# Six PSUM banks for the first input projections of a Hymba-style encoder layer, their first weights split earlier and by another engine

## The chip, the cores and the metric

The kernel runs as one program on all 8 cores of one Trainium2 chip. The time is that of the slowest core, in device microseconds (us). Every core computes its own slice of tokens; the cores don't exchange data.

## The reference

One encoder layer is applied to two sequences (a prompt of 256 and a sample of 1024 tokens, width 1024, 16 learned tokens ahead of each):

```python
h = h + FFN_RES * swiglu(rmsnorm(h, ffn1_norm), ffn1_w_gate, ffn1_w_up, ffn1_w_down)
h = h + token_mixing(rmsnorm(h, mix_norm), w_in, lb, hg_norm, conv_w, conv_b, conv_ln_g, conv_ln_b, w_out)
h = h + FFN_RES * swiglu(rmsnorm(h, ffn2_norm), ffn2_w_gate, ffn2_w_up, ffn2_w_down)
return rmsnorm(h, final_norm)[:, N_META:]
```

Inside `token_mixing` one projection `z = u @ w_in` feeds two halves: four heads of a gated linear recurrence that runs in both directions (query q, forget gates f and b, value v, output gate g), and a conv module (a times sigmoid of c, a depthwise conv of 31 taps, layernorm, swish). Both halves go through `w_out`.

## The kernel before

**Stages.** Each core keeps 1040 tokens for the first FFN and 192 of them ("own") for the outputs. The first FFN uses one level of Strassen-like sums; its last part multiplies by the down weights (line 937, 45 "down units" u, the last three for the last output tile). Then comes the mixing, then the second FFN on the own tokens.

**Precision.** Every fp32 matmul is three fp32r matmuls: high weight times high input, high times low, low times high. So each 128 x 1024 block of weights, a unit, is first split: ScalarE rounds it to `S_HIGH` (`high(n)`, line 1403), then VectorE (`low(n)`, line 2054) or GpSimd (`low(n)`, line 797) subtracts to make `S_LOW`. `POOL_UNITS` says whose low parts GpSimd makes: units 0 to 2, and from unit 20 on. `split_done(n)` is what TensorE waits for.

**Units of the mixing.** 0 to 19 are the own projections: q f b, q f b, four pairs a c, q f b, q f b. 20 to 35 are, for each of four heads, the value unit (`project_big`, line 982, in four parts q) and three group units (`project_group`, line 997); 36 to 39 are the g units. A unit sits in one of four slots (`slot_of`), and SyncE reloads a slot (line 683) when TensorE is done with the unit in it, so unit n+4 is loaded after unit n.

**Order.** The list `PLAN` is walked by TensorE, ScalarE and VectorE, each doing its own part of each entry, in order; semaphores tie them together. At `("own", n)`:

- TensorE (`project_own`, line 968) does 24 matmuls into one of two small banks, after `small_free` says that the own projection two before it has been taken.
- VectorE first finishes n-1 (`finish_own`, lines 2080 to 2091), then takes n out of PSUM (`take_own`, lines 2065 to 2069), then does `low(n + 2)`; at units 14 to 19 also three conv taps (line 2192).
- ScalarE does the sigmoid of n (`act_own`, line 1427, and 1429 for f and b) once n is taken, then `high(n + 3)`.

`("row_sums", 0)` (line 842) sums squares over channels for the RMS norm; ScalarE's `roots(1)` and VectorE's `inverse_and_diagonals(1)` turn them into a diagonal; `("spread_r", 0)` (lines 852, 854) spreads it over the partitions, and `r_back` (line 1675) copies it to `R`, which every `take_own` needs.

**Around it.** At the end of the first FFN `into_mixing(u)` squares rows, and makes rows of the mixing's input: high by ScalarE (`mix_input`, line 1183), low by VectorE (`low_part`, line 1682). The last row needs the last down tile, which VectorE takes at line 1930. After unit 19 VectorE makes `BF`, `BB`, `KS` (lines 2225 to 2227); `("rec", 0)` on TensorE (lines 1048, 1050) needs KS. Each later `rec` doubles the length over which the own tokens' recurrence is merged (`merge`, line 1498; `raise_level`, lines 2139, 2140). `act_gates` (lines 1437 to 1440) makes a head's gates, `decayed_keys` (lines 2114 to 2117) scans them, `keep_turned` and `keep_state` (lines 1461 to 1481) copy transposed tiles and states out of the small banks.

Of the kernel before, what the change touches and what calls it, by code (L numbers as in the profile page):

```python
# [100 lines left out]
TAPS_AT = [(10, 10, 12)] * 3 + [(10, 0, 0)]  # L101
PLAN = [("own", 0), ("row_sums", 0), ("own", 1), ("spread_r", 0)] + [("own", n) for n in range(2, len(FIRST_UNITS))]
for _i, _v in enumerate(VALUE):
    PLAN += [("big", (_v, 0)), ("big", (_v, 1))] + [("keys", _i - 1)] * (_i > 0) + [("own_v", _v)] + BETWEEN[3 * _i]
    PLAN += [("taps", TAPS_AT[_i][0]), ("big", (_v, 2)), ("big", (_v, 3)), ("taps", TAPS_AT[_i][1]), ("group", _v + 1)] + BETWEEN[3 * _i + 1]
    PLAN += [("turn", LAST[_i - 1])] * (_i > 0) + [("group", _v + 2), ("turn", _v), ("group", _v + 3), ("taps", TAPS_AT[_i][2])]
    PLAN += [("state", _i - 1)] * (_i > 0) + [("turn_last", _v)] + BETWEEN[3 * _i + 2]
# [21 lines left out]

POOL_UNITS = list(range(3)) + list(range(BIG[0], NUNITS))  # L130

# [70 lines left out]
SUM_BLOCKS = range(3, NF - 2)  # L202
STARTS = [DOWN_UNITS.index((j, (0, 1), F_GROUPS[0])) for j in range(NDOWN)]
INTO_SUMS = {34: (0, 1), 37: (2, 3), 40: (4, 5), 43: (6,)}
INTO_INPUT = {37: (0, 1), 38: (2, 3), 43: (4, 5), 44: (6,)}
# [87 lines left out]
def encoder(nc, x_ring, x_t, consts_d, ffn1_w_gate, ffn1_w_up, ffn1_w_down,  # L293
# [3 lines left out]
    with ctx:  # L297
# [287 lines left out]

        def small_bank(piece):
            return SMALL_BANK[SMALL_AT[piece] % 2]

# [4 lines left out]
        def taken(n):  # L593

            return 2 * UNITS[n][1] + (1 if UNITS[n][0] == "v" else 2)
# [96 lines left out]
        def _(pool):  # L692
# [105 lines left out]

            low(0)
            low(1)  # L800

            pool.wait_ge(down_taken, NTILE - DH)
            pool.wait_ge(step_done, NSTEP)
            pool.dma_start(MS[:], masks_d).then_inc(masks_loaded, 16)
            pool.tensor_copy(HO[:], H[:, :, 0:KEEP]).then_inc(own_placed, 1)
            low(2)
            pool.wait_ge(xh_ready, KD)
            pool.wait_ge(xl_ready, KD)
            pool.wait_ge(own_placed, 1)
            pool.dma_start(before_cols[:], before_d).then_inc(before_loaded, 16)  # L810
            for part, x in enumerate((XH, XL)):
# [3 lines left out]
            ins.then_inc(own_placed, 1)  # L815
            for n in POOL_UNITS[3:]:
                low(n)

        @block.tensor
        def _(pe):  # L820
# [130 lines left out]
            def small_piece_of(piece):  # L951
                if SMALL_AT[piece] >= 2:
                    pe.wait_ge(small_free[SMALL_AT[piece] % 2], SMALL_AT[piece] // 2)
                return small_bank(piece)
# [16 lines left out]
            def project_big(n, q):  # L971

                i = UNITS[n][1]
                if q == 0:
                    pe.wait_ge(*split_done(n))
                    if i:
                        pe.wait_ge(big_taken, taken(VALUE[i - 1]))
                for k in range(BIG_ROWS[q], BIG_ROWS[q + 1]):
                    for p, (w, low) in enumerate(parts(n)):
                        for h in range(2):  # L980
                            a = OWN + h * FH
                            mm = nc.tensor.matmul(PAIR[0][:, h, 0:FH], w[:, k * P:(k + 1) * P], (XL if low else XH)[:, input_row(k), a:a + FH],  # L982
                                                  start=k == p == 0, stop=k == KD - 1 and p == 2)
                if q == len(BIG_ROWS) - 2:
                    mm.then_inc(big_full, 1)

            def project_group(n):

                kind, i = UNITS[n]
                g = int(kind) - 1  # L990
                a, b = GROUPS[g]
                pe.wait_ge(*split_done(n))
                if g == 0 and i:
                    pe.wait_ge(big_taken, taken(LAST[i - 1]))
                for k in range(KD):
                    for p, (w, low) in enumerate(parts(n)):
                        mm = nc.tensor.matmul(GROUP_BANK[g], w[:, k * P:(k + 1) * P], (XL if low else XH)[:, input_row(k), OWN + a:OWN + b],  # L997
                                              start=k == p == 0 and g < 2, stop=k == KD - 1 and p == 2, skip_group_check=g > 0)
                mm.then_inc(big_full, 1)
# [73 lines left out]
            def output(ds, ks):  # L1073

                pe.wait_ge(big_taken, 2 * HEADS)
                for d in ds:
                    pe.wait_ge(*split_done(N_OUT + d))
# [94 lines left out]
        def _(act):  # L1172
# [218 lines left out]
            def into_mixing(u):  # L1391
# [3 lines left out]
                for k in INTO_INPUT.get(u, ()):  # L1395
                    mix_input(k)

            def high(n):
# [6 lines left out]
            ffn(G_FFN1, into_mixing)  # L1405
            high(0)
            high(1)
            act.wait_ge(down_taken, NTILE - DH)
            squared(1, KD - 1)
            mix_input(KD - 1)  # L1410
            act.wait_ge(step_done, NSTEP)
# [89 lines left out]
            def swish():  # L1501

                for i in range(HEADS):
# [3 lines left out]
                    nc.scalar.activation(YH[:, HEADS + i, :], COUT[:, i, :], ACT.Copy).then_inc(y_high, 1)  # L1507

            act.wait_ge(sides_loaded, 32)
            roots(1)  # L1510
            high(2)
            for what, n in PLAN:
                if what == "own":
                    act_own(n)
                    high(n + 3)
                if what == "big":
# [5 lines left out]
                if what == "group":  # L1522
                    if n in LAST:
                        act_gates(UNITS[n][1])
                    high(n + 3)
                if what == "turn":
                    keep_turned(n, slice(0, 2))
                if what == "turn_last":
                    keep_turned(n, slice(2, 3))
                if what == "state":  # L1530
                    keep_state(n)
# [85 lines left out]
        def _(dve):  # L1617
# [411 lines left out]
            def into_mixing(u):  # L2029
                for k in INTO_SUMS.get(u, ()):  # L2030
                    add_square(1, k)
                for k in INTO_INPUT.get(u, ()):
                    low_part(k, G_MIX, k + 1)

            ffn(G_FFN1, into_mixing)
            add_square(1, KD - 1)
            low_part(KD - 1, G_MIX, KD)

# [3 lines left out]
            def own_step(ins):  # L2042
# [3 lines left out]
                dve.wait_ge(dve_step, steps.now())  # L2046

            def low(n):

                if n >= N_ALL:  # L2050
                    return
                dve.wait_ge(unit_high, n + 1)
                s = slot_of(n)
                tt(S_LOW[s][:], S_RAW[s][:], S_HIGH[s][:].bitcast(F32), ALU.subtract).then_inc(unit_low, 1)  # L2054

# [147 lines left out]

            mean_squares(1)
            inverse_and_diagonals(1)
            dve.wait_ge(own_placed, 1)
            for what, n in PLAN:
                if what == "own" and n:
                    if n == 1:
                        r_back()  # L2210
                        take_own(0)
                    if n != GATE[0]:
                        finish_own(n - 1)
                    take_own(n)
                    if n + 2 < BIG[0]:
                        low(n + 2)
                    taps(TAPS_IN.get(n, 0))
# [235 lines left out]
```

## Time and profile before

| what | value |
|---|---|
| median of 3 runs | 1133.37 us (1130.86 to 1144.9) |
| profiled execution | 1124.82 us |
| its span on the slowest core (core 6) | 1123.0 us (cores: 1115.2 to 1123.0) |
| last down matmul of the first FFN ends | 697.39 us |
| mixing, first own matmul to the last output matmul | 700.01 to 963.5 us |
| busy over the span: TensorE, VectorE, ScalarE, GpSimd | 96%, 78%, 45%, 25% |

All times below are from the start of the span of core 6. PE is TensorE, DVE is VectorE, ACT is ScalarE, POOL is GpSimd, SP is SyncE. PEclk is the granted clock of TensorE, 1.00 for 2.4 GHz and 0.50 for 1.2 GHz. A row of the timeline reads: start, duration, engine, line, operation, out<-in, shapes, count, and in brackets the idle time before it with what ended it.

### The profile page before, as it was taken

Reading aid. Unit: us, or ns where it says so; the run is one execution under the profiler, and the core shown is the slowest. Engines: PE = TensorE matmul, PEld = TensorE weight load, DVE = VectorE, ACT = ScalarE, POOL = GpSimd, SP = SyncE. Lnnn points to the kernel's source line nnn. Section 1 sums busy time; section 2 is a strip of 40 time slices with the busy share of each in tenths; the row PEclk is TensorE's granted clock in tenths of the full one; section 3 lists DMA queues with packets and bytes.
Section 4 is the critical chain, followed back from the end, with each engine's and each line's share of the span. In section 5 each row is a group of like instructions: output and inputs, shape, how many; then the busy total and the mean of one; then the engine's idle time right before and its main releaser. Section 6 shows DMA issues by size and latency. Waiting matters only on the chain.

```text
span 1123.0 us, 20452 instructions; the slowest of 8 cores (1115.2 to 1123.0 us)
## 1 busy us (share of the span) xinstructions
PE 1078.3 (96%) x8362; PEld 1060.0 (94%) x8362; DVE 874.8 (78%) x1310; ACT 501.3 (45%) x837; POOL 277.0 (25%) x310
## 2 busy tenths in 40 slices
PE   6999999999999999999999999999989989999997
PEld 6999999999999999999999999898979988999996
DVE  4898899899999999855675458578769747899775
ACT  5952324223232232444333356443434376777653
POOL 0002242433534425342221111303323330000000
PEclk9999999999999999999999999798989989999998
DMA  8526575747696966999765643362221126777850
GB/s 254 170 72 203 172 211 164 228 138 224 135 230 147 227 156 153 231 263 289 243 192 184 190 126 101 113 197 86 75 59 55 57 76 206 243 252 241 242 185 27
DMA packets 60285, 191.42 MB, mean 170 GB/s; under 512 B 7344, under 2 KB 10688, under 8 KB 60192
## 3 DMA queue, kind: packets, MB, share of 16 engines
q1 hardware_dynamic: 35680, 112.45, 32.9%
q0 software_dynamic: 24512, 77.67, 26.2%
q8 instruction: 66, 1.08, 0.4%
q14 instruction: 27, 0.22, 0.1%
HBM read 148.55 MB, written 41.54 MB: 169 GB/s over the span
## 4 chain that ended last, share of the span: by engine, by line
PE 83%; DVE 8%; DMA 3%; ACT 3%; issue 1%; POOL 1%; SPq 0%; DVEq 0%; ACTq 0%
PE PS L879 36%; PE PS L937 18%; PE PS L1129 6%; PE PS L968 5%; PE PS L997 3%; PE PS L1149 3%; PE PS L1131 2%; PE PS L982 2%; DVE COUT L2192 2%; PE PS L1082 2%; DMA XBF<-operand_P 1%; PE PS L1150 1%; PE PS L1026 1%; PE PS L1048 1%; PE PS L1013 1%
## 5 line engine op out<-in xcount | busy, mean ns | idle before, releaser
L879 PE MATMUL PS<-XB,AW 128*128 128x260 f32 x2496 | 362.3, 284 | 11.3 <-DVE XB L1735 8.2
L879 PEld LDWEIGHTS PS<-XB,AW 128*128 128x128 f32 x2496 | 326.6, 190 | 12.9 <-DVE XB L1735 8.2
L937 PE MATMUL PS<-XB,WH 128*128 128x260 f32 x896 | 145.0, 284 | 2.0 <-DVE XB L1890 2.0
L1403 ACT ACTIVATE S_HIGH<-S_RAW 128x1024 fp32r<-128x1024 f32 x114 | 118.0, 1050 | 41.4 <-DMA S_RAW<-in_w_in 39.1
L879 PE MATMUL PS<-HR,AW 128*128 128x260 f32 x832 | 131.8, 283 | 0.0
L2054 DVE TENSOR_TENSOR S_LOW<-S_RAW,S_HIGH 128x1024 fp32r<-128x1024 f32 x91 | 109.7, 1222 | 23.5 <-ACT S_HIGH L1403 22.1
L937 PEld LDWEIGHTS PS<-XB,WH 128*128 128x128 f32 x896 | 124.0, 190 | 2.2 <-DVE XB L1890 2.2
L797 POOL TENSOR_TENSOR S_LOW<-S_RAW,S_HIGH 128x1024 fp32r<-128x1024 f32 x23 | 69.4, 3019 | 189.6 <-ACT S_HIGH L1403 189.6
L879 PEld LDWEIGHTS PS<-HR,AW 128*128 128x128 f32 x832 | 113.5, 189 | 0.0
L1625 DVE TENSOR_TENSOR WL<-WR,WH 128x1024 fp32r<-128x1024 f32 (+3 forms) x45 | 48.0, 1069 | 73.9 <-ACT WH L1320 73.8
L1824 DVE TENSOR_TENSOR AW<-AR,AW 128x512 fp32r<-128x512 f32 x75 | 99.4, 1332 | 6.1 <-ACT AW L1290 6.1
L1290 ACT ACTIVATE AW<-AR 128x512 fp32r<-128x512 f32 x75 | 46.7, 630 | 128.3 <-PE PS L879 127.1
L1129 PE MATMUL PS<-X,S_HIGH 128*128 128x352 f32 x352 | 96.5, 355 | 0.0
L1290 ACT ACTIVATE AW<-AS 128x512 fp32r<-128x512 f32 x80 | 50.2, 629 | 99.6 <-PE PS L879 97.1
L1320 ACT ACTIVATE WH<-WR 128x1024 fp32r<-128x1024 f32 (+3 forms) x45 | 41.9, 935 | 110.2 <-PE PS L937 102.9
L937 PE MATMUL PS<-XB,WL 128*128 128x260 f32 x448 | 90.7, 284 | 0.0
L1131 PE MATMUL PS<-X,S_LOW 128*128 128x176 f32 x352 | 85.9, 244 | 0.0
L1824 DVE TENSOR_TENSOR AW<-AS,AW 128x512 fp32r<-128x512 f32 x80 | 55.0, 688 | 19.1 <-ACT AW L1290 18.9
L937 PEld LDWEIGHTS PS<-XB,WL 128*128 128x128 f32 x448 | 69.5, 190 | 0.0
L1131 PEld LDWEIGHTS PS<-X,S_LOW 128*128 128x128 f32 x352 | 67.3, 191 | 0.0
L1129 PEld LDWEIGHTS PS<-X,S_HIGH 128*128 128x128 f32 x352 | 66.3, 188 | 0.2
L879 PE MATMUL PS<-XE,AW 128*128 128x260 f32 x320 | 64.4, 283 | 0.0
(325 smaller groups left out, 2314.0 us busy)
## 6 DMA issues: line engine op xcount, KB each, us to landing
operand_P<-QT POOLq DMA_DIRECT2D x110, 260.0 KB, 3.5
S_RAW<-in_w_in SPq DMA_DIRECT2D x40, 512.0 KB, 4.0
XBF<-operand_P POOLq DMA_DIRECT2D x56, 260.0 KB, 4.3
QRT<-in_ffn_w_down POOLq DMA_DIRECT2D x11, 1024.0 KB, 12.7
down_sum<-DSM POOLq DMA_DIRECT2D x11, 1024.0 KB, 8.2
S_RAW<-in_ffn_w_gate SPq DMA_DIRECT2D x22, 512.0 KB, 4.9
S_RAW<-in_ffn_w_up SPq DMA_DIRECT2D x22, 512.0 KB, 5.3
S_RAW<-in_ffn_w_down SPq DMA_DIRECT2D x22, 512.0 KB, 4.6
```

Source lines behind the costliest of these rows:

```text
L797: pool.tensor_tensor(S_LOW[s][:], S_RAW[s][:], S_HIGH[s][:].bitcast(F32), ALU.subtract).then_inc(pool_low, 1)
L879: mm = nc.tensor.matmul(PAIR[bank_of(n)][:, q, 0:qw], w[:, slot, kk * P:(kk + 1) * P], x[:, q * qw:(q + 1) * qw], start=first, stop=kk == ...
L937: mm = nc.tensor.matmul(bank[:, q, 0:qw], wt[:, slot, col:col + P], x[:, q * qw:(q + 1) * qw], start=opens, stop=last and wt is WL)
L968: mm = nc.tensor.matmul(bank[:, 0:x.shape[1]], w[:, k * P:(k + 1) * P], x, start=k == p == 0, stop=k == KD - 1 and p == 2)
L1129: nc.tensor.matmul(bank[:, 0:2 * KEEP], S_HIGH[s][:, k * P:(k + 1) * P], X2[:, k].rearrange("p a t -> p (a t)"), start=k == 0, stop=False)
L1131: mm = nc.tensor.matmul(bank[:, 0:KEEP], S_LOW[s][:, k * P:(k + 1) * P], X2[:, k, 0, :], start=False, stop=k == KD - 1)
L1290: nc.scalar.activation(AWH[:, low_slot(n), :], src, ACT.Copy).then_inc(high_cast, 1)
L1320: nc.scalar.activation(WH[:, slot, 0:n], WR[:, slot, 0:n], ACT.Copy).then_inc(split_hi[slot], 1)
L1403: nc.scalar.activation(S_HIGH[slot_of(n)][:], S_RAW[slot_of(n)][:], ACT.Copy).then_inc(unit_high, 1)
L1625: tt(WL[:, s, 0:n], WR[:, s, 0:n], WH[:, s, 0:n].bitcast(F32), ALU.subtract).then_inc(split_lo[s], 1)
L1824: tt(AWL[:, slot, :], src, AWH[:, slot, :].bitcast(F32), ALU.subtract).then_inc(low_left, 1)
L2054: tt(S_LOW[s][:], S_RAW[s][:], S_HIGH[s][:].bitcast(F32), ALU.subtract).then_inc(unit_low, 1)
```

## The change

- Own projections 0 to 19 go round six banks (4, 5, 0, 1, 2, 3) in place of two, with waits that keep the value and group projections, which use banks 0 to 3, behind them; g units 38 and 39 use banks 0 and 1.
- Units 0 and 1 are split at down units 43 and 44, among the making of the input rows, the low parts by VectorE; unit 2 right after. GpSimd keeps only units from 20 on. The last input row is made before its square.
- `AHEAD` is 5: at own n ScalarE does `high(n + 5)` and VectorE `low(n + 5)`. Units 3 and 4 are split around the norm's roots.
- `row_sums` moves behind own 1, `spread_r` behind own 3, `r_back` and `take_own(0)` into own 0's entry.
- `("rec", 0)` moves from behind `own_v` to behind the value unit's second half and the second ten taps. `act_gates` moves behind the last transposed piece of its head, and so behind `high`, `keep_state` and `keep_turned`.

```diff
-PLAN = [("own", 0), ("row_sums", 0), ("own", 1), ("spread_r", 0)] + [("own", n) for n in range(2, len(FIRST_UNITS))]
+PLAN = [("own", 0), ("own", 1), ("row_sums", 0), ("own", 2), ("own", 3), ("spread_r", 0)] + [("own", n) for n in range(4, len(FIRST_UNITS))]
+NFIRST, AHEAD = len(FIRST_UNITS), 5
+OWN_RING = (4, 5, 0, 1, 2, 3)
 for _i, _v in enumerate(VALUE):
-    PLAN += [("big", (_v, 0)), ("big", (_v, 1))] + [("keys", _i - 1)] * (_i > 0) + [("own_v", _v)] + BETWEEN[3 * _i]
-    PLAN += [("taps", TAPS_AT[_i][0]), ("big", (_v, 2)), ("big", (_v, 3)), ("taps", TAPS_AT[_i][1]), ("group", _v + 1)] + BETWEEN[3 * _i + 1]
+    PLAN += [("big", (_v, 0)), ("big", (_v, 1))] + [("keys", _i - 1)] * (_i > 0) + [("own_v", _v)] + BETWEEN[3 * _i] * (_i > 0)
+    PLAN += [("taps", TAPS_AT[_i][0]), ("big", (_v, 2)), ("big", (_v, 3)), ("taps", TAPS_AT[_i][1])] + BETWEEN[3 * _i] * (_i == 0) + [("group", _v + 1)] + BETWEEN[3 * _i + 1]
...
-POOL_UNITS = list(range(3)) + list(range(BIG[0], NUNITS))
+POOL_UNITS = list(range(BIG[0], NUNITS))
...
+FIRST_SPLITS = (43, 44)
...
             def small_piece_of(piece):
-                if SMALL_AT[piece] >= 2:
+                what, n = piece[:2]
+                if what == "own" and n < NFIRST:
+                    if n >= len(OWN_RING):
+                        pe.wait_ge(*free(("own", n - len(OWN_RING))))
+                elif what == "own" and n in GATE[2:]:
+                    pe.wait_ge(big_taken, taken(VALUE[-1]))
+                elif SMALL_AT[piece] >= 2:
...
             ffn(G_FFN1, into_mixing)
-            high(0)
-            high(1)
             act.wait_ge(down_taken, NTILE - DH)
+            mix_input(KD - 1)
             squared(1, KD - 1)
-            mix_input(KD - 1)
...
+            high(2)
             act.wait_ge(sides_loaded, 32)
             roots(1)
-            high(2)
+            for n in range(3, AHEAD):
+                high(n)
             for what, n in PLAN:
                 if what == "own":
                     act_own(n)
-                    high(n + 3)
+                    if n in GATE:
+                        high(n + 3)
+                    elif n + AHEAD < BIG[0] + 3:
+                        high(n + AHEAD)
...
                 if what == "group":
-                    if n in LAST:
-                        act_gates(UNITS[n][1])
                     high(n + 3)
...
                 if what == "turn_last":
                     keep_turned(n, slice(2, 3))
+                    act_gates(UNITS[n][1])
...
             ffn(G_FFN1, into_mixing)
-            add_square(1, KD - 1)
             low_part(KD - 1, G_MIX, KD)
+            add_square(1, KD - 1)
+            low(2)
...
             mean_squares(1)
+            low(3)
             inverse_and_diagonals(1)
+            low(4)
             dve.wait_ge(own_placed, 1)
             for what, n in PLAN:
-                if what == "own" and n:
-                    if n == 1:
+                if what == "own":
+                    if n == 0:
                         r_back()
-                        take_own(0)
-                    if n != GATE[0]:
+                    elif n != GATE[0]:
                         finish_own(n - 1)
                     take_own(n)
-                    if n + 2 < BIG[0]:
-                        low(n + 2)
+                    if n + AHEAD < BIG[0]:
+                        low(n + AHEAD)
```

Left out are the waits that keep banks 0 to 3 apart (before `big` of unit 20, `group` of unit 21 and the output), and the calls of `high` and `low` at `FIRST_SPLITS`.

## Rows read from the trace of the kernel before

**Rows 1.** Waits of TensorE in the mixing: who waited for whom, total, times, longest.

```profile
PE PS L1058 <- ACT ST L1481: 3.8, 1, 3.8
PE PS L968 <- DVE ZT L2069: 3.5, 2, 2.5
PE PS L968 <- POOL S_LOW L797: 2.6, 1, 2.6
PE PS L1048 <- DVE KS L2227: 2.5, 1, 2.5
PE PS L968 <- DVE S_LOW L2054: 0.9, 1, 0.9
```

**Rows 2.** Stretches of the mixing: length, busy and count of each engine, granted clock, DMA.

```profile
697.39:717.04 19.65, 16.07 (x72) 14.54 (x73) 9.30 (x14) 6.34 (x9) 12.94 (x8) 0.65 0.26 79
...
766.63:801.12 34.49, 31.80 (x187) 29.35 (x187) 23.01 (x50) 10.87 (x26) 15.16 (x6) 0.90 0.20 65
801.12:834.07 32.95, 28.37 (x176) 25.59 (x176) 31.38 (x72) 12.97 (x26) 9.81 (x3) 0.98 0.23 64
```

**Rows 3.** The chain that ended last: start, duration, engine, tile, line, count.

```profile
700.01 5.40 PE PS L968 x24
705.41 3.64 PE PS L842 x18
...
713.95 1.75 PE PS L852 x4
...
720.83 29.75 PE PS L968 x264
...
780.59 6.88 PE PS L982 x24
787.47 3.72 PE PS L997 x24
...
847.19 4.86 PE PS L982 x24
```

**Rows 4.** Timeline of VectorE at the end of the first FFN.

```profile
693.82 3.72 DVE L1682 SCALAR_TENSOR_TENSOR XL<-H,CON,XH 128x1040 fp32r<-128x1040 f32 x3
697.46 0.69 DVE L1930 SCALAR_TENSOR_TENSOR H<-PS,H 128x520 f32<-128x520 f32 x1
```

**Rows 5.** Timeline of ScalarE: after the row sums, then around own 1.

```profile
710.97 1.04 ACT L1403 ACTIVATE S_HIGH<-S_RAW 128x1024 fp32r<-128x1024 f32 x1
...
719.68 0.36 ACT L1427 ACTIVATE ZS<-ZT 128x192 f32<-128x192 f32 x1 [1.43 <-DVE ZT L2069]
...
720.20 1.04 ACT L1403 ACTIVATE S_HIGH<-S_RAW 128x1024 fp32r<-128x1024 f32 x1
```

**Rows 6.** Timeline of VectorE: takes of own 0, 1 and 2, and the taps at own 18.

```profile
716.54 0.36 DVE L2069 TENSOR_TENSOR ZT<-PS,R 128x192 f32<-128x192 f32 x1
...
719.30 0.34 DVE L2069 TENSOR_TENSOR ZT<-PS,R 128x192 f32<-128x192 f32 x1
719.57 1.21 DVE L2054 TENSOR_TENSOR S_LOW<-S_RAW,S_HIGH 128x1024 fp32r<-128x1024 f32 x1
...
721.22 0.34 DVE L2069 TENSOR_TENSOR ZT<-PS,R 128x192 f32<-128x192 f32 x1
...
764.66 5.04 DVE L2192 SCALAR_TENSOR_TENSOR COUT<-GLU,CON,COUT 128x176 f32<-128x176 f32 x3
```

**Rows 7.** The chain around own 15, where VectorE waits for ScalarE.

```profile
755.26 1.07 ACT S_HIGH L1403
756.36 1.23 DVE S_LOW L2054
...
763.27 0.94 DVE COUT L2192 x3
```

**Rows 8.** Timeline of GpSimd: the low part of unit 20.

```profile
764.07 2.65 POOL L797 TENSOR_TENSOR S_LOW<-S_RAW,S_HIGH 128x1024 fp32r<-128x1024 f32 x1 [44.43 <-ACT S_HIGH L1403]
```

**Rows 9.** Timeline of VectorE ahead of the output product.

```profile
933.02 0.89 DVE L2202 TENSOR_TENSOR YL<-COUT,YH 128x704 fp32r<-128x704 f32 x1
```

More of the change, by code:

```diff
@@ L586, in small_bank @@
         def small_bank(piece):
+            what, n = piece[:2]
+            if what == "own" and n < NFIRST:
+                return BANK[OWN_RING[n % len(OWN_RING)]]
+            if what == "own" and n in GATE[2:]:
+                return BANK[GATE.index(n) - 2]
             return SMALL_BANK[SMALL_AT[piece] % 2]
@@ L797, in low @@
                 pool.tensor_tensor(S_LOW[s][:], S_RAW[s][:], S_HIGH[s][:].bitcast(F32), ALU.subtract).then_inc(pool_low, 1)
-            low(0)
-            low(1)
             pool.wait_ge(down_taken, NTILE - DH)
@@ L805, in _ @@
             pool.tensor_copy(HO[:], H[:, :, 0:KEEP]).then_inc(own_placed, 1)
-            low(2)
             pool.wait_ge(xh_ready, KD)
@@ L809, in _ @@
             pool.wait_ge(own_placed, 1)
+            pool.wait_ge(sq_ready, KD)
             pool.dma_start(before_cols[:], before_d).then_inc(before_loaded, 16)
@@ L815, in _ @@
             ins.then_inc(own_placed, 1)
-            for n in POOL_UNITS[3:]:
+            for n in POOL_UNITS:
                 low(n)
@@ L951, in small_piece_of @@
             def small_piece_of(piece):
-                if SMALL_AT[piece] >= 2:
+                what, n = piece[:2]
+                if what == "own" and n < NFIRST:
+                    if n >= len(OWN_RING):
[3 more added lines that the diff above has]
+                elif SMALL_AT[piece] >= 2:
                     pe.wait_ge(small_free[SMALL_AT[piece] % 2], SMALL_AT[piece] // 2)
@@ L977, in project_big @@
                         pe.wait_ge(big_taken, taken(VALUE[i - 1]))
+                    else:
+                        pe.wait_ge(*free(("own", NFIRST - 6)))
+                        pe.wait_ge(*free(("own", NFIRST - 5)))
                 for k in range(BIG_ROWS[q], BIG_ROWS[q + 1]):
@@ L994, in project_group @@
                     pe.wait_ge(big_taken, taken(LAST[i - 1]))
+                elif g == 0:
+                    pe.wait_ge(*free(("own", NFIRST - 4)))
+                    pe.wait_ge(*free(("own", NFIRST - 3)))
                 for k in range(KD):
@@ L1075, in output @@
                 pe.wait_ge(big_taken, 2 * HEADS)
+                for n in GATE[2:]:
+                    pe.wait_ge(*free(("own", n)))
                 for d in ds:
@@ L1396, in into_mixing @@
                     mix_input(k)
+                if u in FIRST_SPLITS:
+                    high(FIRST_SPLITS.index(u))
             def high(n):
@@ L2033, in into_mixing @@
                     low_part(k, G_MIX, k + 1)
-            ffn(G_FFN1, into_mixing)
-            add_square(1, KD - 1)
-            low_part(KD - 1, G_MIX, KD)
-            steps = Count()
-            def own_step(ins):
-                ins.then_inc(dve_step, 1)
-                steps.add()
-                dve.wait_ge(dve_step, steps.now())
+                if u in FIRST_SPLITS:
+                    low(FIRST_SPLITS.index(u))
             def low(n):
@@ L2054, in low, with own_step @@
                 tt(S_LOW[s][:], S_RAW[s][:], S_HIGH[s][:].bitcast(F32), ALU.subtract).then_inc(unit_low, 1)
+            ffn(G_FFN1, into_mixing)
+            low_part(KD - 1, G_MIX, KD)
+            add_square(1, KD - 1)
+            low(2)
+            steps = Count()
+            def own_step(ins):
+                ins.then_inc(dve_step, 1)
+                steps.add()
+                dve.wait_ge(dve_step, steps.now())
             def take_own(n):
```

## The prediction

> **What bounds the kernel now.** I read the busy shares first: TensorE is busy nearly all the span, so what can move is where it waits and where its clock is low. The view of waits shows where, in the mixing [rows 1]: 2.6 us for GpSimd's low part of unit 0; 0.96 and 0.9 around the spreading of the norm (the shorter of the two ZT waits is 3.5 - 2.5); 2.5 for KS ahead of the first `rec`; 3.8 and 2.5 near the g units. The view of stretches prices the clock [rows 2]: a mean of 0.65 over the first 19.65 us means that 0.35 x 2 of it, 13.7 us, ran at 0.50 (1.2 GHz), after an idle 2.6 us; 0.90 over 34.49 us means 6.9 us at 0.50, after the idle 2.5 us for KS. What that costs is in the chain [rows 3]: an own unit took 5.40 us at 0.50, and eleven took 29.75, 2.70 each, at 1.00; half a value unit 6.88 against 4.86. The third stretch of rows 2 matters too: VectorE is busy 31.4 of 32.95 us there, from the moment it takes head 0's gates (801.12), so a delay of that moment goes on to the end nearly whole.
>
> **The sum is made for that moment, and then for the tail.** Call S the start of `spread_r`; before it was 713.95 - 0.16 = 713.8, so the gates came at S + 87.3.
>
> *Start.* VectorE goes through three low parts in 3.72 us from 693.82, then takes the last down tile at 697.46 [rows 4]. Two more low parts of weights, 1.14 each by their pitch to the next instruction (719.57 to 721.22, less the two short ones of `finish_own`, 0.5) [rows 6], put that take at 699.75 to 700.4. TensorE waits for it, so it starts at 700.5, not 700.0: GpSimd's wait goes, the tile is late next, and the change costs 0.5. Own 0 and 1 then run without the 3.64 us of row sums between them. I take 2.5 us for the low clock in them (bounds: 0, and the 5.1 of both wholly at 0.50, as 2 x 5.25 - 2 x 2.70), so they end at 700.5 + 5.4 + 2.5 = 708.4. The row sums took 3.64 at 0.50 [rows 3]; nothing shows them at 1.00, so 1.8 to 3.64, and I take 2.7: they end at 711.1, call it RS.
>
> *Units 2 to 4.* ScalarE reached the next `high` 1.9 us after the row sums (709.05 to 710.97) [rows 5, 3]. So low 3 is there at RS + 1.9 + 1.1 + 1.2 = RS + 4.2, while own 2 ends at RS + 2.7: a wait of 1.5. Own 3 ends at RS + 6.9, and there `spread_r` starts: S = 718.0, which is 4.2 later than before, with two own units more behind it (5.4 us of work).
>
> *The loop.* Here I expect the loss. Before, ScalarE's `high(n + 3)` was made one step ahead of VectorE's `low(n + 2)`. Now `low(n + 5)` stands right after `take_own(n)` on VectorE and needs `high(n + 5)`, which ScalarE begins only after the sigmoid of n, which waits for `take_own(n)`. What is queued behind the waiting low is `finish_own(n)` and `take_own(n + 1)`, and ScalarE waits for that. Each step is a trip: take to sigmoid 719.30 to 719.68 = 0.38; sigmoids to `high` 0.52 for f and b, about half for q [rows 5, 6]; high to low 1.10 [rows 7]; low, finish, next take 1.65 (q: 1.4). That is 3.65 for f and b, 3.1 for q, 10.4 for the three, against 8.1 of TensorE. For a pair a, c only c makes the trip (a: 0.27 + 1.13), 5.0 to 5.5 against 5.4, so nothing is lost there. T(0), the first take, is S + 2.75 (before: 716.54 [rows 6] - 713.8); low 5 is there at S + 5.7, own 4 ends at S + 5.0; after unit 5 each wait is 0.7 to 1.0 until unit 10, and a short one by the cast of the masks and before unit 19. I add 5.4 us. TensorE ends own 19 at S + 2.3 + 16 x 2.70 + 5.4 = S + 50.9; before S + 52.8. Six banks don't help: TensorE waits for weights, not for banks.
>
> *Unit 20.* Its high stands at step 15 behind T(15). Step 14 has a trip and three taps (0.94 [rows 7]): T(15) = T(14) + 4.1 = S + 49.45, high done at + 1.95, GpSimd's low takes 2.65 [rows 8]: S + 54.1. TensorE waits 3.2. After the 2.5 us for KS the clock fell and cost 3.1 (6.88 - 4.86, and 1.1 in the `rec`); I take 2.5. Own and both halves of the value (4.9 + 2.8 + 4.9) then end at S + 69.3.
>
> *KS and rec 1.* Three GpSimd low parts now lie on the taps of steps 16 to 19. The row for that: three taps took 5.04 us while GpSimd made the low parts of units 20 and 21, 0.94 without [rows 6 to 8]. With 2 x 3.1 lost so, KS is done at S + 67.3, so the KS wait (2.5) and its slow clock go. But `rec(0)` is now taken after both tens of taps: KS 67.3, value's own part 0.35, taps 3.2, value 1.0, a wait for GpSimd 1.0, taps 3.2, scores 1.15 (durations as before): S + 77.2, and TensorE, after `rec(0)` and the group unit (2.6, 3.9), is at `rec(1)` at S + 75.8: a new wait of 1.4. It ends at S + 79.8, and 7.5 us later, as before (793.6 to 801.1), the gates are there: S + 87.3. So all new waits eat all that is saved, and what stays is the shift of S, +4.2. Bounds: -1 (low clock only 1 us at the start, half the loop's waits) to +8 (clock lost again in the row sums, 2.5, and KS or rec 1 later by one low part of GpSimd, 2.6).
>
> By the Trainium skill (SBUF — State Buffer, Who interferes with whom), a VectorE instruction with two SBUF inputs and a GpSimd one that reads SBUF block each other for a whole instruction; the taps' row agrees. It speaks for taking units 0 to 2 off GpSimd, and against leaving 20 and on there with their highs earlier: without it the wait at rec 1 would be none, and the shift 2.8.
>
> *The VectorE-bound stretch.* `high(26)` is no longer behind `act_gates`, so its low part falls on the twelve taps: 0 to 1.3, I take 0.7. TensorE's wait for the key weights (line 1474), at the end of this stretch, stays.
>
> *The tail.* With `act_gates` behind `keep_state`, the 3.8 us wait (for ST) shrinks to 0.7. But `high(39)` still waits for the take of unit 36, which waits for the conv variance's root, now behind the gates on ScalarE; own 39 waits longer for its low part than the 2.5 now. The output product needs the low conv rows, done at 933.9 [rows 9], and VectorE's sequence to them comes 0.9 sooner; then the added wait for own 39's take, + 0.75. It starts at 933.8, not 935.6: -1.8. Bounds: 0 and the whole 3.8.
>
> *Sum.* 4.2 + 0.7 - 1.8 = +3.1 us. The profiled execution, 1124.8 (span 1123.0), would be 1127.9. The median of the runs shown is 8.6 above it; on that, 1133.4 + 3.1 = 1136.5.
>
> **Rivals.**
>
> *The lows come in time (faster).* If `high(n + 5)` doesn't wait for the take, because ScalarE gets ahead, the 5.4 and the 5.7 at unit 20 go. Then rec 0 is reached after KS, rec 1 waits nothing, and the gates come 29.3 us after own 19 in place of 34.5; own 19 ends 3.2 earlier: -8.4 + 0.7 - 1.8 = -9.5, 1124. For it: the banks and the early highs are ample. Against: the two queues' order, which I see no way around. It decides once a trip is under 2.70.
>
> *The gaps cost the clock (slower).* In the stretch of trips TensorE idles about a quarter of each unit. Before, waits of 0.96 and 0.9 within 5 us left the clock at 1.00; 2.6 and 2.5 in one piece took it. If it falls there, a unit takes 5.0, more than a trip. With 13.7 us at 0.50, as at the start, that is 1.2 units lost, 4.2 us; through the a, c pairs as well up to 20. I take 9 more than the forecast: 1145. By the Trainium skill (TensorE: Matmul & The Clock Gate, HAM oscillation — how this bites in real kernels) a loop that waits each round can run at half clock each round; the row of the two short waits speaks against it here, the longer stretch for it.
>
> *It nets to nothing.* The start saves more clock than I take (5 us), and the loop still costs: between -4 and +0.5, 1132.
>
> **How the numbers follow.** The forecast 0.52, lows in time 0.2, clock 0.13, nothing 0.15. The forecast's own range is 1132 to 1142. The range for 8 in 10 reaches down past the middle of the faster case and up to the slower one, and has to hold the spread of the runs (14 us over three): 1125 to 1147. Measurement tells about 2% from no change, 22.7 us; every case lies within 13, so within 2% 0.95, faster 0.02, slower 0.03.
>
> **What would show it.** Right: the first own matmul some 3.1 us after the last down matmul; own 0 and 1 back to back and the clock up within them; waits of TensorE for VectorE's S_LOW, six or so of 0.6 to 1.5, in units 3 to 10, with VectorE waiting for ScalarE's S_HIGH before each; a wait of about 3 for GpSimd's S_LOW before the first value unit; no KS wait; a wait before rec 1; ST gone from the waits and a longer one for GpSimd's S_LOW at the last g unit. Wrong: own units 4 to 19 in one piece of 43 us, or VectorE's lows never waiting for a high; then the faster rival holds. An own unit of over 4 us among them shows the slower one.

## The result, and the profile after

The changed kernel took 1140.98 us (median of 20 runs), the kernel before 1132.66 in the same runs: ratio 1.0073, 95% interval 1.0043 to 1.0103, some 8 us slower. The profiled execution's span is 1130.3 us against 1123.0. I had forecast +3.1, a ratio of 1.0028: the direction came, the size is too small by about 5. In one experiment below (e6_before_rec0_gates) one die was disturbed while the profile was taken, so its rows are of core 6, on the other die. I count again to the moment of head 0's gates (the first take of Z on VectorE), counted from the end of the last down matmul: 103.8 us before, 114.5 after, +10.7 where I had +4.2. From there to head 3's gates 108.4 in both; from there to the output product 26.1 before, 24.2 after.

Waits of TensorE in the mixing, changed kernel (total, times, longest), against [rows 1]:

```profile
PE PS L979 <- DVE S_LOW L2066: 5.4, 8, 1.5
PE PS L1065 <- DVE SC L2195: 5.1, 1, 5.1
PE PS L979 <- POOL S_LOW L805: 5.1, 1, 5.1
PE PS L1030 <- ACT WT L1493: 4.1, 1, 4.1
PE PS L979 <- DVE H L1953: 3.1, 1, 3.1
PE PS L996 <- POOL S_LOW L805: 2.7, 1, 2.7
PE PS L1065 <- ACT MB L1517: 1.2, 1, 1.2
PE PS L1075 <- ACT ST L1500: 0.7, 1, 0.7
...
PE PS L1065 <- DVE KS L2254: 0.4, 1, 0.4
```

Each wait that I had named is there: H for the last down tile (3.1), eight for VectorE's low parts, GpSimd's low part ahead of unit 20 (2.7, forecast 3.2), the scores SC ahead of rec 1. ST fell from 3.8 to 0.7 and a wait of 5.1 for the last g unit took its place; KS fell from 2.5 to 0.4. The SC wait is 5.1 where I had 1.4. The wait for WT, the key weights, is no new one, though [rows 1] does not show it; before it was:

```profile
PE PS L1013 <- ACT WT L1474: 4.6, 1, 4.6
```

The stretches of the changed kernel (length, busy and count of each engine, granted clock, DMA), against [rows 2]: last down matmul to `spread_r`, to the end of own 19, to the wait at rec 1, to the gates, and the stretch in which VectorE bounds.

```profile
696.06:717.73 21.67, 17.05 (x115) 16.79 (x115) 15.36 (x15) 8.14 (x10) 6.50 (x11) 0.80 0.32 98
717.73:769.69 51.96, 48.08 (x391) 44.75 (x390) 33.31 (x79) 21.15 (x33) 0.00 (x0) 0.98 0.55 161
769.69:792.00 22.31, 19.18 (x112) 17.19 (x112) 22.28 (x40) 8.01 (x16) 11.38 (x5) 1.00 0.16 52
792.00:810.54 18.54, 13.39 (x74) 12.02 (x75) 9.05 (x23) 5.27 (x16) 3.72 (x2) 0.72 0.20 57
810.54:843.00 32.46, 28.56 (x176) 25.59 (x174) 32.39 (x72) 11.50 (x21) 8.44 (x3) 1.00 0.21 62
```

The reader should see two things. In the third stretch VectorE is busy 22.28 of 22.31 us: it, not TensorE, sets the pace there. And the half clock stands in the fourth: 0.28 x 2 x 18.54 = 10.4 us of it, right behind the 5.1 us wait.

The loop of trips on VectorE (start, duration, in brackets the wait), then on ScalarE:

```profile
724.42 0.35 DVE L2095 TENSOR_TENSOR ZT<-PS,R 128x192 f32<-128x192 f32 x1
726.40 1.23 DVE L2066 TENSOR_TENSOR S_LOW<-S_RAW,S_HIGH 128x1024 fp32r<-128x1024 f32 x1 [1.63 <-ACT S_HIGH L1424]
727.54 0.38 DVE L2111 TENSOR_SCALAR FF<-ZS,OLB,LB 128x192 f32<-128x192 f32 x1
...
728.06 0.35 DVE L2095 TENSOR_TENSOR ZT<-PS,R 128x192 f32<-128x192 f32 x1
```

```profile
724.80 0.36 ACT L1446 ACTIVATE ZS<-ZT 128x192 f32<-128x192 f32 x1 [1.83 <-DVE ZT L2095]
725.07 0.35 ACT L1448 ACTIVATE AF<-ZT 128x192 f32<-128x192 f32 x1
725.33 1.04 ACT L1424 ACTIVATE S_HIGH<-S_RAW 128x1024 fp32r<-128x1024 f32 x1
```

From take to take 728.06 - 724.42 = 3.64; the forecast trip was 3.65. Take, sigmoids, high and low follow each other with nothing between.

VectorE ahead of the scores, and GpSimd in the same time:

```profile
784.31 0.95 DVE L2254 TENSOR_TENSOR KS<-AF,AB 128x768 f32<-128x768 f32 x1
...
785.44 3.21 DVE L2218 SCALAR_TENSOR_TENSOR COUT<-GLU,CON,COUT 128x176 f32<-128x176 f32 x10
788.57 1.03 DVE L2123 TENSOR_TENSOR VT<-PS,R 128x848 f32<-128x848 f32 x1
789.52 6.51 DVE L2218 SCALAR_TENSOR_TENSOR COUT<-GLU,CON,COUT 128x176 f32<-128x176 f32 x10
795.96 0.41 DVE L2194 TENSOR_TENSOR SC<-PS,ident 128x256 f32<-128x256 f32 x1
```

```profile
788.21 5.12 POOL L805 TENSOR_TENSOR S_LOW<-S_RAW,S_HIGH 128x1024 fp32r<-128x1024 f32 x2 [8.43 <-ACT S_HIGH L1424]
```

The first ten taps took 3.21 with GpSimd idle, the second ten 6.51 under the low parts of units 23 and 24. The take of VT, which reads PSUM, was not held up: it took 1.03 in e8_lows_after_rec0 too, where GpSimd stood idle.

### The profile page after: what moved, and what is told of

The parts are those of the page before. It is cut to its first block, busy times and chain, and to the rows that moved or that the text cites. A ratio compares the mean times of both kernels' runs of the same rounds, so it can differ in the third digit from the quotient of the medians.

```text
span 1130.3 us, 20457 instructions; the slowest of 8 cores (1121.7 to 1130.3 us)
## 1 busy us (share of the span) xinstructions
PE 1075.3 (95%) x8362; PEld 1054.0 (93%) x8362; DVE 878.8 (78%) x1313; ACT 499.8 (44%) x837; POOL 260.3 (23%) x307
## 4 chain that ended last, share of the span: by engine, by line
PE 78%; DVE 12%; ACT 4%; DMA 3%; issue 1%; POOL 1%; SPq 0%; DVEq 0%; ACTq 0%
PE PS L884 36%; PE PS L942 17%; PE PS L1148 6%; DVE COUT L2218 3%; PE PS L1014 3%; PE PS L1168 3%; PE PS L1150 2%; DVE S_LOW L2066 2%; PE PS L1101 2%; PE PS L996 2%; PE PS L979 2%; DMA XEF<-operand_P 2%; ACT S_HIGH L1424 1%; PE PS L1169 1%; PE PS L1043 1%
## 5 line engine op out<-in xcount | busy, mean ns | idle before, releaser
L2066 DVE TENSOR_TENSOR S_LOW<-S_RAW,S_HIGH 128x1024 fp32r<-128x1024 f32 x94 | 117.4, 1265 | 42.4 <-ACT S_HIGH L1424 41.1
L805 POOL TENSOR_TENSOR S_LOW<-S_RAW,S_HIGH 128x1024 fp32r<-128x1024 f32 x20 | 53.1, 2661 | 175.8 <-ACT S_HIGH L1424 175.8
L1150 PEld LDWEIGHTS PS<-X,S_LOW 128*128 128x128 f32 x352 | 67.3, 191 | 0.0
```

Source lines behind the costliest of these rows:

```text
L805: pool.tensor_tensor(S_LOW[s][:], S_RAW[s][:], S_HIGH[s][:].bitcast(F32), ALU.subtract).then_inc(pool_low, 1)
L1150: mm = nc.tensor.matmul(bank[:, 0:KEEP], S_LOW[s][:, k * P:(k + 1) * P], X2[:, k, 0, :], start=False, stop=k == KD - 1)
```

## The experiments

The ratios are against the kernel before in the same runs (first set 1124.18 us, second 1125.39, third 1125.47). The ratio of e9 rests on two runs, those of e3 and e12 on three and four. The other columns are read in each run's profiled execution, in us, on its slowest core; the third column is the mean of the second over all eight cores (e6: cores 4 to 7). It is needed, because the cores of one execution differ: by 1.4 in the changed kernel (113.2 to 114.6), by 2.8 before (102.8 to 105.6), by 5.9 in e1 (103.6 to 109.5). A difference on one core alone that is smaller than this means nothing.

```
kernel                    ratio, 95% interval       head 0's gates    mean   from there   from there
                                                    after last down          to head 3's  to output
before                    1                         103.8             104.1  108.4        26.1
changed                   1.0073, 1.0043 to 1.0103  114.5             114.2  108.4        24.2
e1_low_behind             1.0014, 0.9978 to 1.0050  107.3             106.8  109.0        24.2
e2_rec0_between_taps      0.9990, 0.9979 to 1.0002  106.2             105.8  109.6        24.2
e3_gates_first            1.0108, 1.0092 to 1.0123  114.3             113.2  108.5        25.3
e4_both                   0.9918, 0.9903 to 0.9932   97.3              97.5  110.0        24.2
e5_before_rec0            0.9914, 0.9881 to 0.9948   97.9              96.9  108.0        26.1
e6_before_rec0_gates      0.9928, 0.9893 to 0.9962   96.4              96.9  108.4        26.1
e7_two_banks              1.0056, 1.0017 to 1.0096  113.8             114.5  103.7        24.4
e8_lows_after_rec0        1.0000, 0.9966 to 1.0034  108.1             107.4  109.0        24.2
e9_high_ahead_of_sigmoid  0.9942, 0.9920 to 0.9963  102.7             101.8  106.8        24.2
e10_g_high_first          0.9996, 0.9964 to 1.0028  103.2             102.9  106.8        25.9
e11_one_early_split       0.9998, 0.9955 to 1.0043  103.1             100.2  106.8        25.9
e12_before_reordered      0.9958, 0.9942 to 0.9974   97.5              97.4  109.2        25.9
```

**The low part one step behind its high** (changed kernel, VectorE):

```diff
-                    if n + AHEAD < BIG[0]:
-                        low(n + AHEAD)
+                    if 0 < n and n + AHEAD - 1 < BIG[0]:
+                        low(n + AHEAD - 1)
```

> One part changed: VectorE's low part goes back to one step behind ScalarE's high part, low(n + 4) at own n, while high(n + 5), the six banks and all else stay. Trip theory (take, sigmoid, high, low as one chain a step): the waits of TensorE for VectorE's S_LOW in units 5 to 19 (some 4 us) fall to under 1.5 in all, own units 4 to 19 take 44 to 45 us in place of 49; unit 20's high is made by the time it is wanted, so the 2.7 us wait for GpSimd goes; together 6 to 8 us faster than the changed kernel, which is level with the kernel before or up to 4 us faster than it; the wait at rec 1 stays between 2 and 5 us. Rival (four slots, so the loads and not the order of the queues hold the low parts back): the waits stay at 4 us or grow, and the time is within 2 us of the changed kernel.

Its waits:

```profile
PE PS L1065 <- DVE SC L2195: 5.1, 1, 5.1
...
PE PS L979 <- DVE S_LOW L2066: 2.6, 3, 1.5
```

Eight waits for low parts became three (5.4 to 2.6 us), GpSimd's 2.7 at unit 20 went altogether, and the gates came 7.2 sooner (7.4 in the mean). That is 1.7 more than the 5.5 of waits: a unit between two waits took 2.92 from the start of its first to the end of its last matmul, against 2.70 from start to start in a run of units, so each of the six waits that went had cost 0.2 beyond its gap, 1.2 of the 1.7. The wait at rec 1 stayed at 5.1: the loop and rec 1 are two losses.

**rec 0 between the taps** (changed kernel, all engines):

```diff
-... ("big", (_v, 3)), ("taps", TAPS_AT[_i][1])] + BETWEEN[3 * _i] * (_i == 0) + [("group", _v + 1)]
+... ("big", (_v, 3))] + BETWEEN[3 * _i] * (_i == 0) + [("taps", TAPS_AT[_i][1]), ("group", _v + 1)]
```

> One part changed: rec 0 goes between the value unit's second half and the second ten taps, so VectorE takes its scores before those taps. Theory (the 5.1 us wait at rec 1 is the twenty taps and GpSimd's two low parts ahead of the take): that wait falls under 1 us and the low clock after it goes, 6 to 8 us faster than the changed kernel. Rival (VectorE is simply late by KS, so the wait only moves): a wait of 3 us or more stands at rec 0, rec 1 or the gates' projection, and less than 3 us are won.

The waits for SC and KS are gone from its list, and the gates came 8.3 sooner (8.4 in the mean): nearly all of it the 5.1, and the 3.3 of half clock behind it (worked out below). The time is 9 us below the changed kernel's, a little more than expected.

**Both together** (the combined kernel):

> Both of the first two edits: low(n + 4) at own n, and rec 0 between the two tens of taps. If both theories hold the gains add, less what both would take from rec 1: 11 to 15 us faster than the changed kernel, 3 to 7 us faster than the kernel before (0.994 to 0.997 of it). If VectorE's own load bounds this part, under 8 us faster than the changed kernel.

The gates came 17.2 sooner than in the changed kernel (16.7 in the mean, against 7.4 + 8.4), and the time is 0.9918 of before: it beats both kernels, by more than expected (9 us below the kernel before, where I had 3 to 7).

**act_gates back where it stood** (the part undone alone: at the group of LAST, ahead of `high(n + 3)`):

> One part undone: act_gates goes back ahead of high, keep_state and the last transposed piece. Theory (the tail gained about 2 us from the move): the 3.8 us wait for ST is back, the one for GpSimd's low part of unit 39 shrinks to about 2.5, and the time is 1 to 3 us above the changed kernel. Rival (the output product hangs on VectorE's sequence after the conv root, which the gates now delay, so the move gains nothing): within 1 us of the changed kernel, or faster.

1.0108 against 1.0073: the new place is worth some 4 us in the changed kernel, more than the 1 to 3 expected. Only 1.1 of it lies between head 3's gates and the output product; from there to the end of the span it took 190.5 in place of 187.2, and 2.1 of these 3.3 are the first 24 matmuls, 5.0 in place of 2.9.

**rec 0's place alone, in the kernel before**: the same line of the plan, all else as before.

> The kernel before, with one thing of the second run's order: rec 0 stands behind both halves of value unit 20 and ahead of the second ten taps, on all engines. Theory A (rec 0's place carries most of the gain): TensorE has the second half of unit 20 (4.9 us) to do while VectorE finishes KS, so the 2.5 us wait for KS goes and with it the 6.9 us at half clock behind it (3.1 us lost there); head 0's gates come 5.6 us sooner after the last down matmul (98 in place of 103.7) and the time is 0.995 of before. Theory B (the early splits and the banks carry the gain of the combined kernel, rec 0's place only mends what they spoil): the KS wait goes but a wait of 2 to 5 for the scores at rec 1 takes its place, and the time is 0.999 to 1.002 of before.

Its waits and the stretch from the second half of unit 20 to the gates:

```profile
PE PS L1058 <- ACT ST L1481: 3.8, 1, 3.8
PE PS L968 <- DVE ZT L2069: 3.5, 2, 2.6
PE PS L968 <- POOL S_LOW L797: 2.6, 1, 2.6
...
PE PS L968 <- DVE S_LOW L2054: 0.9, 1, 0.9
```

```profile
771.39:792.58 21.19, 21.19 (x140) 19.54 (x139) 15.18 (x38) 9.17 (x22) 12.77 (x4) 1.00 0.28 75
```

The list is [rows 1] without the line of KS, and TensorE is busy all of the stretch at full clock. Theory A is shown: the gates at 97.9 (expected 98; mean 96.9), as early as in the combined kernel with its six banks, early splits and VectorE's low parts (97.3; mean 97.5). Moving one item of the plan gives the whole of what the combined kernel gives. The time, 0.9914, is better than theory A's 0.995, which lies just outside its interval. The surplus is not shown to be the edit's: in the profiled execution the last down matmul came 2.7 sooner, and `spread_r` began 13.7 after it on four cores in place of 15.3 to 16.5, both in stretches where the two kernels do the same.

**The same with act_gates moved too**:

> The run above plus act_gates behind keep_turned, as in the change; low parts, banks and head of the plan stay as before. Theory A: the place of act_gates is worth the 4 us that undoing it cost, so this kernel stands at 0.9915 of before, level with the combined kernel (0.9918), and banks, early splits and low parts on VectorE are worth nothing. Theory B (they are worth about the 1.5 us by which own 19 ends sooner after the last down matmul in the combined kernel, and the KS part is theirs): 0.994 to 0.998. The view of waits must show 0.7 for ST in place of 3.8 in both.

0.9928 against 0.9914: no gain. Its waits behind own 3:

```profile
PE PS L968 <- DVE ZT L2068: 4.7, 2, 2.7
PE PS L1058 <- ACT ST L1481: 0.7, 1, 0.7
```

ST fell to 0.7 as expected, but two g units now waited for ZT, 2.75 and 1.95, where one had waited 2.6, and from head 3's gates to the output product it took 26.1 as before. With the changed kernel's own banks for the last two g units the same move shortened that from 25.3 to 24.2. So it is probably the banks of the g units that let the move pay; this I conclude from the two pairs, which differ in more than these banks, and it is not shown.

**Two banks in the combined kernel** (and the old head of the plan: `row_sums` behind own 0, `spread_r` behind own 1):

```diff
-OWN_RING = (4, 5, 0, 1, 2, 3)
+OWN_RING = (4, 5)
```

> The combined kernel (low part one step behind, rec 0 between the taps) with the own ring cut from six banks to two, and with the old head of the plan (own 0, row sums, own 1, spread of the norm), without which two banks cannot work. Banks worth nothing: spread_r starts some 16.5 us after the last down matmul in place of 21.5, one wait of 0.5 to 1 for ZT at own 2, own 19 ends at 68 +- 1 us after the last down matmul (67.7 in the combined kernel), time 0.991 to 0.993 of before. Banks matter: each second own unit waits 0.3 to 0.7 for its bank (VectorE's ZT in the waits), own 19 ends at 71 or later, time 0.995 or more.

```profile
PE PS L979 <- DVE ZT L2095: 4.9, 6, 1.3
PE PS L857 <- DVE T L1683: 4.2, 1, 4.2
...
PE PS L979 <- DVE GA L2092: 2.6, 2, 1.3
PE PS L979 <- DVE ZT L2092: 2.2, 3, 0.7
```

The miss was mine: 1.0056, and gates 16.5 later (17.0 in the mean); 6.3 of it came back up to head 3's gates (103.7 in place of 110.0). There are eleven waits for a bank to be taken (9.7 in all), and one of 4.2 for T, the norm's operand, which stands on VectorE behind `low(3)` and so behind ScalarE's `high(3)`. This last one belongs to the old head of the plan, not to the banks. So this order of low parts needs the banks, while the kernel before reaches the gates as early without them (e5). That the banks pay for the early low parts and for nothing more is my reading of the two runs.

**GpSimd's low parts off the taps** (changed kernel, GpSimd):

```diff
             for n in POOL_UNITS:
+                if n == VALUE[0] + 3:
+                    pool.wait_ge(rec_taken, 1)
                 low(n)
```

> The changed kernel with one wait more on GpSimd: the low part of unit 23 (and so of 24, behind it) begins only after VectorE has taken rec 0, and so no longer lies on the second ten taps. Theory A (two causes at rec 1: rec 0 is taken too late, and GpSimd's low parts double the ten taps ahead of it): the taps take 3.2 in place of 6.5, the wait at rec 1 is 1.8 in place of 5.1, the clock stays high behind it (1.5 to 2 saved in the group unit), the gates come 5 us sooner, time 0.9955 to 0.998 of the changed kernel (1.003 to 1.005 of before). Rival (the order alone: the taps would be slow in any case, or the low parts fall on the takes that follow): wait at rec 1 stays 4 to 5, time 1.006 to 1.009 of before.

Its taps on VectorE, and its wait:

```profile
787.44 3.20 DVE L2220 SCALAR_TENSOR_TENSOR COUT<-GLU,CON,COUT 128x176 f32<-128x176 f32 x10
```

```profile
PE PS L1067 <- DVE SC L2197: 1.8, 1, 1.8
```

Taps 3.20, wait 1.8, both to the tenth as theory A had them: of the 5.1 at rec 1, 3.3 are GpSimd's. The gates came 6.4 sooner (6.8 in the mean), but 2.8 of the 6.4 were there before own 4 began, where the two kernels do the same: that is clock, not the edit. The group unit behind rec 1 still took 5.48 on this core, at half clock for most of it. On the other cores the expectation held in part: rec 1 and that unit together took 6.5 us, which is full clock, on five cores and 8.0 to 9.4 on three, against 9.4 to 10.7 on all eight in the changed kernel. The time, 1.0000 of before, is a little better than theory A's 1.003 to 1.005, whose lower end its interval just reaches.

**high ahead of the sigmoid** (changed kernel with rec 0 between the taps; ScalarE, units ahead of the value units):

```diff
+                    if n not in GATE and n + AHEAD < BIG[0] + 3:
+                        high(n + AHEAD)
                     act_own(n)
                     if n in GATE:
                         high(n + 3)
-                    elif n + AHEAD < BIG[0] + 3:
-                        high(n + AHEAD)
```

> The changed kernel with rec 0 between the taps and, in the own units ahead of the value units, ScalarE's high(n + 5) ahead of the sigmoid of n in place of behind it; VectorE's low(n + 5) stays right behind its take of n. Theory A (the trip take, sigmoid, high, low is what TensorE waits for in units 3 to 10): a high then waits for nothing but its weights, VectorE's low no longer waits for it, the waits for S_LOW fall from 5.4 to 1.5 or less, GpSimd's 2.7 at unit 20 goes, and the time is that of the combined kernel, 0.990 to 0.993 of before. Rival (VectorE's own work per unit, take, low, finish, is too long for a unit of 2.7, whatever the order): the waits stay at 4 to 5 and the time at 0.997 to 1.0.

```profile
PE PS L979 <- DVE ZT L2095: 4.0, 1, 4.0
...
PE PS L979 <- DVE S_LOW L2066: 0.3, 1, 0.3
```

The trip is shown by its second cure: 5.4 became 0.3, own 4 to 19 ran in one piece. But TensorE then waited 4.0 at unit 20's own part for VectorE's takes, which had fallen behind, and ran that part and some of the next at half clock (5.35 and 5.65 in place of 2.9 and 4.8); time 0.9942, not 0.9918. Part of the lag, on VectorE and on GpSimd:

```profile
758.45 0.93 DVE L2220 TENSOR_SCALAR COUT<-GLU,CON 128x176 f32<-128x176 f32 x3
...
759.83 2.47 DVE L2220 TENSOR_SCALAR COUT<-GLU,CON 128x176 f32<-128x176 f32 x1
762.22 2.86 DVE L2218 SCALAR_TENSOR_TENSOR COUT<-GLU,CON,COUT 128x176 f32<-128x176 f32 x2
```

```profile
759.80 2.39 POOL L805 TENSOR_TENSOR S_LOW<-S_RAW,S_HIGH 128x1024 fp32r<-128x1024 f32 x1 [52.48 <-ACT S_HIGH L1424]
762.39 2.48 POOL L805 TENSOR_TENSOR S_LOW<-S_RAW,S_HIGH 128x1024 fp32r<-128x1024 f32 x1 [0.20 <-ACT S_HIGH L1424]
```

Three such taps took 0.93 just before; the next one alone took 2.47, the whole of a low part on GpSimd.

**high first in the g units too** (on top of the last):

> The run above and, in the g units too, high(n + 3) ahead of act_own(n). Theory of the tail: own 39 waits 5.1 for its low part because ScalarE makes high(39) behind the sigmoid of unit 36, whose take stands on VectorE behind the root of the conv variance, which stands on ScalarE behind act_gates; ahead of it high(39) starts when act_gates and the root are done, 2.8 us sooner, so the wait falls to about 2.3 and the time by 2.5 to 3 us: 0.9965 to 0.998 of the run above. Rival: the take of unit 36 or the conv rows' low parts end last instead, and the wait moves to the output product (ZT or YL): within 0.1% of the run above.

```profile
PE PS L1030 <- DVE ZT L2095: 7.9, 2, 6.5
...
PE PS L979 <- POOL S_LOW L805: 0.9, 1, 0.9
```

```profile
918.41 2.82 DVE L2276 TENSOR_TENSOR COUT<-COUT,CSQ 128x704 f32<-128x704 f32 x1
...
929.20 0.40 DVE L2108 SCALAR_TENSOR_TENSOR GS<-ZT,CON,ZS 128x176 f32<-128x176 f32 x1 [2.34 <-ACT ZS L1446]
```

The rival's mechanism held: the wait moved. Its size did not: it had no change, and the time is some 6 us above the run before it. The wait at own 39 fell from 5.1 to 0.9, more than expected, and came back as 6.5 at the turn behind it. Two things lie ahead of VectorE's takes there: GpSimd's low part now falls on the scaling of the conv rows (2.82; 0.89 in the changed kernel), and VectorE waits 2.34 for a sigmoid that stands on ScalarE behind the conv outputs and a high. The output product's first 24 matmuls then took 5.4 in place of 2.9.

**Only one unit split early** (on top of the last):

> The run above with only unit 0 split during the last down products; unit 1's high stands behind the last input row on ScalarE, its low part behind the last input row's low part on VectorE. My reading of the start: the take of the last down tile, for which TensorE waits 3.1, stands behind two low parts of 1.14 each; with one the wait is 2.0. Then 1 us less, 0.999 of the run above, and perhaps less half clock behind it. Rival: the highs or the input row on ScalarE end last, and own 0 or own 1 waits 1 more: the same time or 1 us more.

The H wait fell from 3.1 to 2.0 as expected, but 0.7 for an input row and 0.6 for a low part took its place: own 0 and 1 end 10.7 after the last down matmul, 10.3 in the run above. The gates came 2.7 sooner in the mean over the cores, but not on the slowest one, and the time is the same: no gain.

**The kernel before with the orders alone**:

> The kernel before with orders alone: rec 0 between the taps, act_gates behind keep_turned, high(n + 3) ahead of act_own in the g units, and the banks of the change for the last two g units; no ring of six, low parts of units 0 to 2 on GpSimd, no early splits. Theory: six banks and early splits are worth the 0.6 to 1.5 us by which the gates came sooner in the combined kernel, so this kernel lies within 2 us of the second run of this set: 0.985 to 0.9905 of before. Rival (they are worth more, as the two-bank run might be read): 0.993 or more.

The gates stand at 97.5, as the theory has it, but the time is 0.9958, which is the rival's figure, though not for its reason. It is 5 us above e5_before_rec0. The tail is that of the high-first run (6.5 for ZT, 25.9 to the output product), and from the output product to the end of the span it took 190.3, as there (190.9), against 187.3 in e5: 3 of the 5 us. So nothing of the banks and splits is missed ahead of the gates, and the order of the g units spoils most of the rest.

## Why the prediction was right in direction and too small

**The start, right.** TensorE waited 3.14 (forecast 3.1). Own 0 and 1 took 8.65 (7.9), the row sums 2.0 (2.7), the wait ahead of own 3 was 1.48 (1.5), own 3 itself 3.83 at partly half clock (2.7). `spread_r` came 21.67 after the last down matmul, 16.4 before: 5.3 later, not 4.2.

**The loop, right.** The trip was 3.64 (3.65) and VectorE waited for S_HIGH ahead of each low. Seven waits of 0.45 to 0.71 behind `spread_r` sum to 3.9, each with 0.2 more as above, and the spread took 3.0 (2.3): own 19 ended at S + 52.0 (forecast S + 50.9). Both cures (e1, e9) remove the waits. "Six banks don't help" held for the trip, which waits for weights. But the early low parts do need them: in e7, without the trip but with two banks, eleven waits for a bank came to 9.7.

**Unit 20, the clock's place wrong.** I charged 2.5 for half clock behind the 3.2 wait. The wait was 2.7 and the clock stayed at 1.00 in that stretch, so both halves of the value ended at S + 67.2, not S + 69.3. That is the core shown, and core 4; on the other six the first half took 6.3 in place of 5.0, so there the wait cost 1.3, still not 2.5.

**KS and rec 1: the step that failed.** The order of events held: KS done at S + 67.5 (67.3), its wait nearly gone, rec 0 taken behind both tens of taps, rec 1 waiting for the scores. Mis-sized was the term "a wait for GpSimd 1.0, taps 3.2": the two low parts cost the second ten taps 3.3. So the scores were done 2.2 later than forecast and TensorE was there 1.5 sooner: 1.4 + 2.2 + 1.5 = 5.1. Missing altogether was the clock behind that wait. The timeline of TensorE behind it, a little cut,

```profile
801.67 0.65 PE L1014 MATMUL PS<-XH,S_HIGH 128*128 128x336 f32 x1
802.12 0.48 PE L1014 MATMUL PS<-XL,S_HIGH 128*128 128x336 f32 x1
...
804.96 0.31 PE L1014 MATMUL PS<-XH,S_HIGH 128*128 128x336 f32 x1
```

shows matmuls of one shape at 0.48 and then at 0.31. rec 1 took 4.5 (2.6) and the group unit 5.3 (3.97): 3.3 more. In sum S 1.1 later than forecast, scores 2.2, clock 3.3: 6.6 on top of the 4.2, 10.8 for a measured 10.7. My bounds for this moment were -1 to +8, and 10.7 (10.1 in the mean over the cores) lies outside them. That the time still fell within 1132 to 1142 is in part luck: the later stretches gave 0.8 more than I had. The contention was among my rows (three taps in 5.04, [rows 6]) and I had applied it to the steps of units 16 to 19, but to this place only with 1.0, although the highs of units 23 and 24 follow right behind.

By the Trainium skill (SBUF — State Buffer, Who interferes with whom) the engine that comes second is blocked for the whole instruction of the other, not slowed. The trace agrees: 2.47 for one tap beside GpSimd's 2.39; and of GpSimd's 5.12, 3.8 lay beside the second ten taps, which lost 3.3. By that rule, applied in full, these taps would have been put at 3.2 plus nearly all of GpSimd's time beside them.

**The later stretches.** From gates to gates nothing changed (108.4; I had +0.7). The tail gave 1.9 up to the output product (1.8).

**The rivals.** "The lows come in time" fell with the trip. "The gaps cost the clock" fell where I had put it: the loop's stretch stands at 0.98. By the Trainium skill (TensorE: Matmul & The Clock Gate, HAM oscillation — how this bites in real kernels) a loop that waits each round can drop each round; waits of 0.45 to 0.71 between units of 2.9 did not here. The clock was lost behind one long wait after the loop, and this and the wait itself brought the time half of the way to that rival's (it stood 9 above the forecast; +8.3 in place of +3.1 is 5 above). "It nets to nothing" fell.

**Left open.** Why the clock falls behind a given wait on one core and not on another (below). How much of the 4 us by which act_gates' place differs in e3 is clock. What the banks of the last two g units give alone.

## What to carry to other kernels

Before widening buffers, look at what an in-order queue makes each item wait for: here one item of the plan, `rec(0)` moved behind work that TensorE could do meanwhile, gave all that six banks, early splits and moved low parts gave together once they had been put right, without any of them. Where a helper's long instructions slow the critical engine's, as GpSimd's low parts slow the taps, lay them against that engine's timeline for every place they land, after each reordering anew. And where low(n) needs high(n) of another engine, leave a full step between them: one line removed 7 us.

## What the runs showed of the chip that I had not expected

The same wait does not always cost the clock, not even in one execution of one kernel. In the changed kernel all eight cores wait 2.65 to 2.67 us ahead of unit 20. Behind it the first half of the value took 5.0 on cores 4 and 6 and 6.3 on the other six. Its second pair of matmuls on core 6 and on core 0:

```profile
772.85 0.55 PE L996 MATMUL PS<-XL,S_HIGH 128*128 128x424 f32 x2
```

```profile
767.90 0.91 PE L996 MATMUL PS<-XL,S_HIGH 128*128 128x424 f32 x2
```

At the start, behind the same 3.14 us, own 0 and 1 took 8.65, 8.55 and 8.38 on the cores shown of the changed kernel, e1 and e2, and 7.20 on those of e4 and e8. That alone is no gain: in e4 the half clock came in own 2 and 3 instead (9.0 us in place of 7.2 in e8), and `spread_r` began at 21.5 there, at 21.7 in the changed kernel and at 19.7 in e8. So a step's price in one profile carries 1 to 3 us that are not the step's, and a price should be read on all cores.

A shorter wait is not safe either: behind waits of 1.2 to 1.8 at rec 1 the clock fell on three of the eight cores of e8.

A tap with one tile from SBUF and a scalar column (TENSOR_SCALAR) was blocked by GpSimd's low part just as those with two tiles: 2.47 in place of 0.3.
